# Position transform for five of eight groups, mirrored groups read with negated sine

## The chip, the cores and the metric

One Trainium2 chip, one NeuronCore of it. The metric is the device time of one execution, in microseconds (us); times of several executions are given as their median. A profiled execution has a time of its own.

## The reference

An encoder trunk of two layers on x of 1024 positions and 1024 features, all in float32. Each layer projects the normalised x to 2560 columns, splits them, mixes along the positions in three ways, normalises each group of 64 features, projects back and adds, and then adds a SwiGLU block:

```python
h = rms_norm(x, norm_mix_g[l])
q, k, v, z_b, x_c = jnp.split(h @ w_in[l], splits, axis=-1)
mix_a = neighbourhood_attention(q, k, v, rpb[l])        # 8 heads of 64
mix_b = spatial_gating(z_b, ...)                        # GELU, layer norm, 128 x 128 matrix per head
mix_c = fourier_mix(x_c)                                # 4 groups of 64 channels
mix = head_rms_norm(jnp.concatenate([mix_a, mix_b, mix_c], axis=-1), head_norm_g[l])
x = x + mix @ w_out[l]
h = rms_norm(x, norm_ffn_g[l])
x = x + (jax.nn.silu(h @ w_gate[l]) * (h @ w_up[l])) @ w_down[l]
```

The change is in `fourier_mix`: for each group of 64 channels the real part of the two-dimensional DFT over the 1024 positions and the 64 channels, `jnp.real(jnp.fft.fft2(xf, axes=(1, 3), norm="ortho"))`. Its input is real.

## The kernel before, in words

The kernel is written by hand for each engine: each has its own instruction list in program order, and semaphores order them against each other. TensorE does the products. Large products are split in three (`split3`, L1785 to L1787): high times high, high times low, low times high, in a faster 32-bit format, with moving operands of 512 columns. ScalarE makes the high parts of the weights (`piece_hi`, L743), GpSimd the low parts (`piece_lo`, L655), and SyncE loads the raw weights in pieces of 512 KB (`load_piece`, L438) into twelve slots, each load waiting until TensorE is done with what was in the slot or in its place. Pieces 0 and 1 belong to the projection xc, 2 to 5 to z, 6 to 9 to v, 10 to 13 to q, 14 to 17 to k.

The order of TensorE in a layer is: projection xc, projection z, position transform, projection v, spatial products of the gating (L1910), channel transform, projections q and k, attention, output projection, SwiGLU. A projection (`project`) covers 8 banks of PSUM and 8 blocks of 128 features. It first does blocks 0 to 3 over all banks (three products for each bank and block, in the bank order 4 to 7, 0 to 3) and then blocks 4 to 7 bank by bank. Ahead of its first product into a bank it waits until that bank has been read. It waits for its third and fourth piece ahead of block 4.

The Fourier mixing works on x_c in a layout with the positions in the partitions, 8 tiles of 128. VectorE first makes a DFT of length 8 over the tiles (`fft`, 13 operations). Since the input is real it keeps five real and three imaginary parts, tiles 0 to 4 and 5 to 7 of Z. Then TensorE does the rest of the position transform, `position_dft(f, banks)`, for each block f of 128 features: for each of eight groups a it multiplies Z (stationary, 128 features) with a table TW[:, a] (moving, 256 columns: 128 cosine and 128 sine columns), once for the real part (L1882) and, except for groups 0 and 4, once more for the imaginary part (L1884). Groups 5 to 7 take Z of group 8 - a with a sign that is in their table. The products are in full float32 and not split. The results, 2 x 256 columns in a bank of PSUM, are copied to AB, for f = 0 by ScalarE (L884) and for f = 1 by VectorE (L1273). The counter dft_full rises with every second group.

`channel_dft(f)` (L1891, L1892) then multiplies AB (stationary) with two 128 x 128 matrices BD, cosine and sine, and gives for each group a tile with 128 positions in the partitions. ScalarE copies it to MC (L896). After the norm of the heads, `turn_batch` (L2003) turns the tiles of MB (gating) and MC back into the layout with features in the partitions: a transpose on TensorE with the identity as the moving operand, four tiles to a batch, eight batches, interleaved with the attention's first eight steps. ScalarE (`bt_hi`, L949) and VectorE (L1373) read them out; for MC they write with a step of eight elements, since position a + 8c is in group a.

Around the transform: ScalarE does the GELU of z bank by bank (L879), then the four copies to AB, then the high parts of pieces 7, 8, 14, 15, 9 and 10. GpSimd does the low parts of pieces 7 and 8, then the power for the layer norm of z (L670), then the low parts of 14, 15, 9 and on. VectorE does the statistics of z, the four copies to AB, and the layer norm (L1277 to L1284). SyncE loads the table TW (L482) and the matrices BD (L430) with the layer's first loads, pieces 7 and 8 when the z projection has ended, pieces 14 and 15 (into the place of Z and its inputs) when dft_full has come to 8, and piece 9 when piece 6 has been used. The transform waits for Z, for TW, and for the GELUs of the banks that it writes.

Of the kernel before, what the change touches and what calls it, by code (L numbers as in the profile page):

```python
# [24 lines left out]
ACT = mybir.ActivationFunctionType  # L25
AX_X = mybir.AxisListType.X

P = 128
# [125 lines left out]
def build(nc, x, win, wout, wom, wg, wu, wd, bias, wsp, bsp, lng, lnb, gmix, ghead, gffn, gfin,  # L154
          tw, bd, ident, out):
    ctx = ExitStack()
    with ctx:
        def at(name, kb, shape, dt=F32):
            return nc.alloc_sbuf_tensor_at(name, shape, dt, offset=BASE + int(kb * KB))
# [22 lines left out]
        T = at("dft8_sums", AT["T"], [P, 4, WB])  # L182
        AB = at("dft_t", AT["AB"], [P, 2, 8, 256])
        VB = [at("v_band0", AT["VB0"], [P, 4, WA]), at("v_band1", AT["VB1"], [P, 4, WA])]
        TW = at("twiddle", AT["TW"], [P, 8, 2, 256])
        L = at("logits", AT["L"], [P, 4, NKEY])
# [38 lines left out]
        shared = small[0]  # L225
        BD = keep("channel_dft", [P, 2, P])
        WSP = keep("w_spatial_t", [P, HB, P])
# [192 lines left out]
        def _(sp):  # L420
# [53 lines left out]
            for l in range(DEPTH):  # L474
# [16 lines left out]
                load_piece(l, 8)  # L491
                sp.wait_ge(dft_full, l * 8 + 8)
                load_piece(l, 14)
# [211 lines left out]
        def _(act):  # L705
# [152 lines left out]
            for l in range(DEPTH):  # L858
# [22 lines left out]

                for b in range(4):
                    act.wait_ge(dft_full, l * 8 + b + 1)
                    nc.scalar.activation(AB[:, 0, 2 * b:2 * b + 2, :], B[4 + b][:, :], ACT.Copy).then_inc(ab_act, 1)  # L884
                for p in (7, 8, 14, 15, 9, 10):
# [178 lines left out]
        def _(dve):  # L1064
# [152 lines left out]
            for l in range(DEPTH):  # L1217
# [52 lines left out]

                for b in range(4):
                    dve.wait_ge(dft_full, l * 8 + 4 + b + 1)
                    nc.vector.tensor_copy(AB[:, 1, 2 * b:2 * b + 2, :],  # L1273
                                          B[b][:, :].rearrange("p (a n) -> p a n", a=2)).then_inc(ab_dve, 1)
                dve.wait_ge(ln_rstd, l + 1)
# [479 lines left out]
        def _(pe):  # L1755
# [33 lines left out]
            for l in range(DEPTH):  # L1789
# [85 lines left out]
                def position_dft(f, banks):  # L1875

                    m = slice(f * P, (f + 1) * P)
                    for a in range(8):
                        bank = B[banks + a // 2][:, (a % 2) * 256:(a % 2 + 1) * 256]
                        zr, zi = min(a, 8 - a), 4 + min(a, 8 - a)  # L1880
                        both = a not in (0, 4)
                        mm = nc.tensor.matmul(bank, Z[:, zr, m], TW[:, a, 0, :], start=True, stop=not both)  # L1882
                        if both:
                            mm = nc.tensor.matmul(bank, Z[:, zi, m], TW[:, a, 1, :], start=False, stop=True)  # L1884
                        if a % 2:
                            mm.then_inc(dft_full, 1)

                def channel_dft(f):
                    for a in range(8):
                        bank = B[a // 2][:, (a % 2) * 256 + f * P:(a % 2) * 256 + (f + 1) * P]  # L1890
                        nc.tensor.matmul(bank, AB[:, f, a, 0:P], BD[:, 0, :], start=True, stop=False)  # L1891
                        mm = nc.tensor.matmul(bank, AB[:, f, a, P:2 * P], BD[:, 1, :], start=False, stop=True)  # L1892
                    mm.then_inc(cd_full, 1)
# [8 lines left out]
                position_dft(1, 0)  # L1902
                project(2, lambda n, b: pe.wait_ge(ab_act if n < 4 else ab_dve, l * 4 + n % 4 + 1))

# [8 lines left out]
                pe.wait_ge(v_dve, l * 4 + 4)  # L1913
                pe.wait_ge(ab_dve, l * 4 + 4)
                channel_dft(0)
# [77 lines left out]
                def turn_batch(i):  # L1993

                    b = BATCHES[i]
                    pe.wait_ge(hs_norm, l * 2 + 2)
                    pe.wait_ge(k_raw, l * 8 + 8)
                    if i >= 2:
                        pe.wait_ge(bt_lo, l * 8 + i - 1)
                    src = (MB, MC)[b // 4]  # L2000
                    f, q = divmod(b % 4, 2)
                    for n in range(4):
                        mm = nc.tensor.transpose(B[6 + b % 2][:, n * P:(n + 1) * P],  # L2003
                                                 src[:, 4 * q + n, f * P:(f + 1) * P], IDENT[:, :])
                    mm.then_inc(bt_full, 1)
# [224 lines left out]
def constants():  # L2230

    b = np.arange(P)[:, None, None]
    a = np.arange(8)[None, :, None]
    c = np.arange(P)[None, None, :]
    th = 2 * np.pi * (b * (a + 8 * c) % S) / S
    sign = np.where(np.arange(8) > 4, -1.0, 1.0)[None, :, None]
    tw = np.stack([np.concatenate([np.cos(th), -np.sin(th)], 2),
                   np.concatenate([np.sin(th), np.cos(th)], 2) * sign], 2)
    f = np.arange(P)
    same = f[:, None] // DH == f[None, :] // DH  # L2240
    ph = 2 * np.pi * ((f[:, None] % DH) * (f[None, :] % DH) % DH) / DH
    scale = (S * DH) ** -0.5
    bd = np.stack([np.cos(ph) * same * scale, np.sin(ph) * same * scale], 1)


    return dict(tw=tw.astype(np.float32), bd=bd.astype(np.float32), ident=np.eye(P, dtype=np.float32))
# [51 lines left out]
```

## Time and profile before

| | us |
|---|---|
| median of 3 runs | 2098.77 (2098.16 to 2099.92) |
| profiled execution, its time | 2100.28 |
| its span, first to last instruction | 2098.5 |
| TensorE busy | 2072.3 |
| VectorE busy | 1445.7 |
| ScalarE busy | 835.8 |
| GpSimd busy | 228.9 |
| granted TensorE clock, mean | 0.999 |

PE is TensorE's matmuls, PEld its weight loads, DVE VectorE, ACT ScalarE, POOL GpSimd, SP SyncE. Times in the trace count from the span's start. Busy time of TensorE counts an instruction from its start to its end, although the next one starts before that; the chain of waits gives each instruction only the time until the next one could go on. A wait is put down to what ended last before it.

### The profile page before, as it was taken

Reading aid. Unit: us, or ns where it says so; the run is one execution under the profiler, and the core shown is the slowest. Engines: PE = TensorE matmul, PEld = TensorE weight load, DVE = VectorE, ACT = ScalarE, POOL = GpSimd, SP = SyncE. Lnnn points to the kernel's source line nnn. Section 1 sums busy time; section 2 is a strip of 40 time slices with the busy share of each in tenths; the row PEclk is TensorE's granted clock in tenths of the full one; section 3 lists DMA queues with packets and bytes.
Section 4 is the critical chain, followed back from the end, with each engine's and each line's share of the span. In section 5 each row is a group of like instructions: output and inputs, shape, how many; then the busy total and the mean of one; then the engine's idle time right before and its main releaser. Section 6 shows DMA issues by size and latency. Waiting matters only on the chain.

```text
span 2098.5 us, 27997 instructions
## 1 busy us (share of the span) xinstructions
PE 2072.3 (99%) x10420; PEld 1711.9 (82%) x10420; DVE 1445.7 (69%) x2358; ACT 835.8 (40%) x1466; POOL 228.9 (11%) x103
## 2 busy tenths in 40 slices
PE   8999999999999999999999999999999999999998
PEld 7888778887888888888888887788878888888887
DVE  6414684788977777787843237747888777777877
ACT  5221574453333333444622216734423333334443
POOL 1323024300000000000023310332000000000000
PEclk9999999999999999999999999999999999999999
DMA  5122333314433336633221214431243333384333
GB/s 195 51 91 71 125 118 111 111 61 137 169 101 101 101 102 245 213 96 96 77 89 59 83 60 141 141 131 55 85 165 131 101 106 101 106 290 137 96 100 121
DMA packets 108694, 244.93 MB, mean 117 GB/s; under 512 B 11536, under 2 KB 16528, under 8 KB 108304
## 3 DMA queue, kind: packets, MB, share of 16 engines
q1 hardware_dynamic: 94688, 214.83, 31.8%
q10 hardware_dynamic: 13872, 28.31, 3.8%
q8 instruction: 84, 1.38, 0.3%
q14 instruction: 50, 0.41, 0.1%
HBM read 192.25 MB, written 50.86 MB: 116 GB/s over the span
## 4 chain that ended last, share of the span: by engine, by line
PE 92%; DVE 5%; issue 1%; DMA 1%; ACT 1%; ACTq 0%; POOL 0%; DVEq 0%
PE bank L1785 27%; PE bank L1787 27%; PE bank L1786 27%; PE bank L1966 2%; PE bank L1947 2%; PE bank L1933 2%; DVE s_lo L1179 1%; PE bank L1882 1%; PE bank L1884 0%; DVE t_lo L1447 0%; PE bank L1988 0%; PE bank L1892 0%; PE bank L1891 0%; PE bank L1910 0%; PE bank L1981 0%
## 5 line engine op out<-in xcount | busy, mean ns | idle before, releaser
L1785 PE MATMUL bank<-t_hi,s_hi 128*128 128x512 f32 (+1 forms) x1336 | 517.5, 387 | 3.9 <-DVE hid_g L1560 2.4
L1787 PE MATMUL bank<-t_hi,s_lo 128*128 128x512 f32 (+1 forms) x1336 | 516.4, 387 | 0.0
L1786 PE MATMUL bank<-t_lo,s_hi 128*128 128x512 f32 (+1 forms) x1336 | 516.4, 386 | 0.0
L1785 PEld LDWEIGHTS bank<-t_hi,s_hi 128*128 128x128 f32 x1336 | 250.8, 188 | 57.7 <-DVE hid_g L1560 3.2
L1787 PEld LDWEIGHTS bank<-t_hi,s_lo 128*128 128x128 f32 x1336 | 250.9, 188 | 51.0
L1786 PEld LDWEIGHTS bank<-t_lo,s_hi 128*128 128x128 f32 x1336 | 250.9, 188 | 50.6
L655 POOL TENSOR_TENSOR w_lo<-w_raw,w_hi 128x1024 fp32r<-128x1024 f32 x65 | 167.9, 2594 | 966.2 <-ACT w_hi L743 824.5
L1785 PE MATMUL bank<-b_hi,s_hi 128*128 128x512 f32 x528 | 206.0, 390 | 0.2
L1787 PE MATMUL bank<-b_hi,s_lo 128*128 128x512 f32 x528 | 205.5, 389 | 0.0
L1786 PE MATMUL bank<-b_lo,s_hi 128*128 128x512 f32 x528 | 205.4, 389 | 0.0
L1785 PE MATMUL bank<-h_hi,w_hi 128*128 128x512 f32 x512 | 201.0, 393 | 0.0
L1787 PE MATMUL bank<-h_hi,w_lo 128*128 128x512 f32 x512 | 199.4, 389 | 0.0
L1786 PE MATMUL bank<-h_lo,w_hi 128*128 128x512 f32 x512 | 199.2, 389 | 0.0
L779 ACT ACTIVATE s_hi<-w_u 128x512 fp32r<-128x512 f32 x142 | 89.7, 631 | 222.4 <-PE bank L1787 176.9
L779 ACT ACTIVATE s_hi<-w_down 128x512 fp32r<-128x512 f32 x154 | 97.3, 632 | 198.4 <-PE bank L1787 196.4
L1179 DVE TENSOR_TENSOR s_lo<-w_down,s_hi 128x512 fp32r<-128x512 f32 x154 | 107.7, 700 | 73.6 <-ACT s_hi L779 73.4
L779 ACT ACTIVATE s_hi<-w_g 128x512 fp32r<-128x512 f32 x142 | 89.5, 630 | 163.0 <-PE bank L1787 101.7
L1785 PE MATMUL bank<-w_hi,h_hi 128*128 128x512 f32 (+1 forms) x384 | 137.6, 358 | 8.9 <-DVE h_lo L1074 8.7
L1787 PE MATMUL bank<-w_hi,h_lo 128*128 128x512 f32 (+1 forms) x384 | 136.8, 356 | 0.0
L1786 PE MATMUL bank<-w_lo,h_hi 128*128 128x512 f32 (+1 forms) x384 | 136.8, 356 | 0.0
L743 ACT ACTIVATE w_hi<-w_raw 128x1024 fp32r<-128x1024 f32 x67 | 69.9, 1056 | 133.2 <-DMA w_raw<-in_win 110.0
L1785 PEld LDWEIGHTS bank<-b_hi,s_hi 128*128 128x128 f32 x528 | 99.1, 188 | 21.3 <-issue 0.9
(222 smaller groups left out, 3266.3 us busy)
## 6 DMA issues: line engine op xcount, KB each, us to landing
w_g<-in_wg SPq DMA_DIRECT2D x44, 512.0 KB, 3.6
w_u<-in_wu SPq DMA_DIRECT2D x44, 512.0 KB, 4.5
t_raw<-hidden_t SPq DMA_DIRECT2D x88, 256.0 KB, 2.6
bias<-in_bias SPq DMA_DIRECT2D x24, 768.0 KB, 5.8
w_raw<-in_win SPq DMA_DIRECT2D x34, 512.0 KB, 3.9
t_raw<-hidden_b SPq DMA_DIRECT2D x66, 256.0 KB, 2.6
hidden_b<-hid_g SPq DMA_DIRECT2D x60, 256.0 KB, 2.0
hidden_t<-hid_x SPq DMA_DIRECT2D x44, 256.0 KB, 2.0
```

What stands on the lines that cost most here:

```text
L655: nc.gpsimd.tensor_tensor(WL[s][:, :], WR[s][:, :], WH[s][:, :], ALU.subtract).then_inc(w_ready, 1)
L743: nc.scalar.activation(WH[s][:, :], WR[s][:, :], ACT.Copy).then_inc(w_hi, 1)
L779: nc.scalar.activation(SH[q % W_RING][:, :], weight_block(q), ACT.Copy).then_inc(s_hi, 1)
L1179: nc.vector.tensor_tensor(SL[q % W_RING][:, :], weight_block(q), SH[q % W_RING][:, :], ALU.subtract)\
L1785: nc.tensor.matmul(bank, lh, rh, start=start, stop=False)
L1786: nc.tensor.matmul(bank, lh, rl, start=False, stop=False)
L1787: return nc.tensor.matmul(bank, ll, rh, start=False, stop=stop)
L1882: mm = nc.tensor.matmul(bank, Z[:, zr, m], TW[:, a, 0, :], start=True, stop=not both)
L1933: mm = nc.tensor.matmul(B[e][:, 0:NKEY].rearrange("p (r c) -> p r c", c=KC), qs[hp, c, q0:q0 + P], grid(ks[hp, c, :])[:, 4 * rr:4 * rr + K ...
L1947: mm = nc.tensor.transpose(B[2 + t % 2][:, n * P:(n + 1) * P], L[:, t % 4, n * P:(n + 1) * P], IDENT[:, :])
L1966: mm = nc.tensor.matmul(B[4 + tile % 2][e * DH:(e + 1) * DH, c * P:(c + 1) * P], VB[j % 2][:, rr + n, h * DH:(h + 1) * DH], PT[:, h % 4, n ...
```

## The change

`position_dft` runs for groups 0 to 4 only: 8 calls for each block f and not 14. TW, AB and the copies to AB shrink to five groups (three copies in place of four, the third of 256 columns), and dft_full counts three for each block. `channel_dft` still makes eight tiles; for groups 5 to 7 it reads AB of group 8 - a and takes the sine matrix with the other sign, which is a third matrix of BD. The positions of these three tiles come out in reverse order, and `turn_batch` puts them right by reading the identity backwards (`IDENT[:, ::-1]`). The value projection waits for three copies from each engine and not four.

```diff
--- before.py
+++ after.py
@@ -180,9 +180,9 @@
         Z = at("dft8", AT["Z"], [P, 8, WB])
         EO = at("dft8_even_odd", AT["EO"], [P, 8, WB])
         T = at("dft8_sums", AT["T"], [P, 4, WB])
-        AB = at("dft_t", AT["AB"], [P, 2, 8, 256])
+        AB = at("dft_t", AT["AB"], [P, 2, 5, 256])
         VB = [at("v_band0", AT["VB0"], [P, 4, WA]), at("v_band1", AT["VB1"], [P, 4, WA])]
-        TW = at("twiddle", AT["TW"], [P, 8, 2, 256])
+        TW = at("twiddle", AT["TW"], [P, 5, 2, 256])
         L = at("logits", AT["L"], [P, 4, NKEY])
         OT = at("att_tok", AT["OT"], [P, HA, DH])
         OC = at("att_heads", AT["OT"], [P, NP, P])
@@ -223,7 +223,7 @@
         IDENT = keep("ident", [P, P])
         ONES = keep("ones", [P, P])
         shared = small[0]
-        BD = keep("channel_dft", [P, 2, P])
+        BD = keep("channel_dft", [P, 3, P])
         WSP = keep("w_spatial_t", [P, HB, P])
         LNG = keep("ln_g", [P, WB])
         LNB = keep("ln_b", [P, WB])
@@ -489,7 +489,7 @@
                 sp.wait_ge(acc_full, l * 40 + 16)
                 load_piece(l, 7)
                 load_piece(l, 8)
-                sp.wait_ge(dft_full, l * 8 + 8)
+                sp.wait_ge(dft_full, l * 6 + 6)
                 load_piece(l, 14)
                 load_piece(l, 15)
                 sp.wait_ge(w_used, used_nth(l, 6))
@@ -879,9 +879,11 @@
                     nc.scalar.activation(UV[:, :, b, :], B[b][:, :].rearrange("p (u n) -> p u n", u=2),
                                          ACT.Gelu_apprx_tanh, scale=RT[:, b:b + 1]).then_inc(z_ev, 1)
 
-                for b in range(4):
-                    act.wait_ge(dft_full, l * 8 + b + 1)
-                    nc.scalar.activation(AB[:, 0, 2 * b:2 * b + 2, :], B[4 + b][:, :], ACT.Copy).then_inc(ab_act, 1)
+                for b in range(3):
+                    act.wait_ge(dft_full, l * 6 + b + 1)
+                    a = slice(2 * b, min(2 * b + 2, 5))
+                    nc.scalar.activation(AB[:, 0, a, :], B[4 + b][:, 0:256 * (a.stop - a.start)], ACT.Copy)\
+                        .then_inc(ab_act, 1)
                 for p in (7, 8, 14, 15, 9, 10):
                     piece_hi(l, p)
 
@@ -1268,10 +1270,12 @@
                 dve.wait_ge(ln_stat, l * 16 + 16)
                 nc.vector.tensor_scalar(LR[:, :], MV[:, :, 1], EPS, None, ALU.add).then_inc(ln_var, 1)
 
-                for b in range(4):
-                    dve.wait_ge(dft_full, l * 8 + 4 + b + 1)
-                    nc.vector.tensor_copy(AB[:, 1, 2 * b:2 * b + 2, :],
-                                          B[b][:, :].rearrange("p (a n) -> p a n", a=2)).then_inc(ab_dve, 1)
+                for b in range(3):
+                    dve.wait_ge(dft_full, l * 6 + 3 + b + 1)
+                    a = slice(2 * b, min(2 * b + 2, 5))
+                    nc.vector.tensor_copy(AB[:, 1, a, :],
+                                          B[b][:, 0:256 * (a.stop - a.start)].rearrange("p (a n) -> p a n", n=256))\
+                        .then_inc(ab_dve, 1)
                 dve.wait_ge(ln_rstd, l + 1)
                 for b in range(8):
                     nc.vector.tensor_scalar(UV[:, 1, b, :], UV[:, 1, b, :], MV[:, b, 0:1], LR[:, b:b + 1],
@@ -1875,21 +1879,21 @@
                 def position_dft(f, banks):
 
                     m = slice(f * P, (f + 1) * P)
-                    for a in range(8):
+                    for a in range(5):
                         bank = B[banks + a // 2][:, (a % 2) * 256:(a % 2 + 1) * 256]
-                        zr, zi = min(a, 8 - a), 4 + min(a, 8 - a)
                         both = a not in (0, 4)
-                        mm = nc.tensor.matmul(bank, Z[:, zr, m], TW[:, a, 0, :], start=True, stop=not both)
+                        mm = nc.tensor.matmul(bank, Z[:, a, m], TW[:, a, 0, :], start=True, stop=not both)
                         if both:
-                            mm = nc.tensor.matmul(bank, Z[:, zi, m], TW[:, a, 1, :], start=False, stop=True)
-                        if a % 2:
+                            mm = nc.tensor.matmul(bank, Z[:, 4 + a, m], TW[:, a, 1, :], start=False, stop=True)
+                        if a % 2 or a == 4:
                             mm.then_inc(dft_full, 1)
 
                 def channel_dft(f):
                     for a in range(8):
                         bank = B[a // 2][:, (a % 2) * 256 + f * P:(a % 2) * 256 + (f + 1) * P]
-                        nc.tensor.matmul(bank, AB[:, f, a, 0:P], BD[:, 0, :], start=True, stop=False)
-                        mm = nc.tensor.matmul(bank, AB[:, f, a, P:2 * P], BD[:, 1, :], start=False, stop=True)
+                        n, sine = min(a, 8 - a), 1 if a < 5 else 2
+                        nc.tensor.matmul(bank, AB[:, f, n, 0:P], BD[:, 0, :], start=True, stop=False)
+                        mm = nc.tensor.matmul(bank, AB[:, f, n, P:2 * P], BD[:, sine, :], start=False, stop=True)
                     mm.then_inc(cd_full, 1)
 
                 pe.wait_ge(fft_step, (l + 1) * FFT_STEPS)
@@ -1900,7 +1904,7 @@
                 for b in range(4):
                     pe.wait_ge(z_ev, l * 8 + 4 + b + 1)
                 position_dft(1, 0)
-                project(2, lambda n, b: pe.wait_ge(ab_act if n < 4 else ab_dve, l * 4 + n % 4 + 1))
+                project(2, lambda n, b: pe.wait_ge(ab_act if n < 4 else ab_dve, l * 3 + n % 4 + 1) if n % 4 < 3 else None)
 
 
                 pe.wait_ge(layer_landed, (l + 1) * (7 * 16))
@@ -1911,7 +1915,7 @@
                                      UV[:, 1, :, h * DH:(h + 1) * DH], start=True, stop=True).then_inc(sp_full, 1)
                 pe.wait_ge(v_act, l * 4 + 4)
                 pe.wait_ge(v_dve, l * 4 + 4)
-                pe.wait_ge(ab_dve, l * 4 + 4)
+                pe.wait_ge(ab_dve, l * 3 + 3)
                 channel_dft(0)
                 channel_dft(1)
                 project(3, lambda n, b: pe.wait_ge(mb_made if n < 4 else mc_made, l * 4 + n % 4 + 1))
@@ -2000,8 +2004,11 @@
                     src = (MB, MC)[b // 4]
                     f, q = divmod(b % 4, 2)
                     for n in range(4):
+                        a = 4 * q + n
+
+                        turn = IDENT[:, ::-1] if b >= 4 and a > 4 else IDENT[:, :]
                         mm = nc.tensor.transpose(B[6 + b % 2][:, n * P:(n + 1) * P],
-                                                 src[:, 4 * q + n, f * P:(f + 1) * P], IDENT[:, :])
+                                                 src[:, a, f * P:(f + 1) * P], turn)
                     mm.then_inc(bt_full, 1)
 
                 def out_product(p, k, m, h, bank, start, stop):
@@ -2230,17 +2237,16 @@
 def constants():
 
     b = np.arange(P)[:, None, None]
-    a = np.arange(8)[None, :, None]
+    a = np.arange(5)[None, :, None]
     c = np.arange(P)[None, None, :]
     th = 2 * np.pi * (b * (a + 8 * c) % S) / S
-    sign = np.where(np.arange(8) > 4, -1.0, 1.0)[None, :, None]
     tw = np.stack([np.concatenate([np.cos(th), -np.sin(th)], 2),
-                   np.concatenate([np.sin(th), np.cos(th)], 2) * sign], 2)
+                   np.concatenate([np.sin(th), np.cos(th)], 2)], 2)
     f = np.arange(P)
     same = f[:, None] // DH == f[None, :] // DH
     ph = 2 * np.pi * ((f[:, None] % DH) * (f[None, :] % DH) % DH) / DH
     scale = (S * DH) ** -0.5
-    bd = np.stack([np.cos(ph) * same * scale, np.sin(ph) * same * scale], 1)
+    bd = np.stack([np.cos(ph) * same * scale, np.sin(ph) * same * scale, -np.sin(ph) * same * scale], 1)
 
 
     return dict(tw=tw.astype(np.float32), bd=bd.astype(np.float32), ident=np.eye(P, dtype=np.float32))
```

## Rows read from the trace of the kernel before

**Rows 1.** The page's first part: busy us, share of the span, instructions.

```profile
PE 2072.3 (99%) x10420; PEld 1711.9 (82%) x10420; DVE 1445.7 (69%) x2358; ACT 835.8 (40%) x1466; POOL 228.9 (11%) x103
```

**Rows 2.** The page's chain that ended last: by engine, then by line.

```profile
PE 92%; DVE 5%; issue 1%; DMA 1%; ACT 1%; ACTq 0%; POOL 0%; DVEq 0%
PE bank L1785 27%; PE bank L1787 27%; PE bank L1786 27%; PE bank L1966 2%; PE bank L1947 2%; PE bank L1933 2%; DVE s_lo L1179 1%; PE bank L1882 1%; PE bank L1884 0%; DVE t_lo L1447 0%; PE bank L1988 0%; PE bank L1892 0%; PE bank L1891 0%; PE bank L1910 0%; PE bank L1981 0%
```

**Rows 3.** Waits of PE: us in total, times, longest; whole span.

```profile
PE bank L1785 <- DVE h_lo L1074: 8.7, 1, 8.7
PE bank L1933 <- DVE minus_max L1358: 3.8, 6, 0.7
...
```

**Rows 4.** Groups by line: count, busy us, mean ns, idle before; the position transform.

```profile
L1882 PE MATMUL bank<-twiddle,dft 128*128 128x256 f32 x64 | 17.7, 379 | 0.0
L1884 PE MATMUL bank<-twiddle,dft 128*128 128x256 f32 x48 | 14.3, 379 | 0.0
```

**Rows 5.** Chain in order of time: start us, us, what; both layers' transform.

```profile
81.58 0.86 PE bank L1882 x4
...
93.67 0.23 PE bank L1785
...
1117.61 0.86 PE bank L1882 x4
...
1129.69 0.23 PE bank L1785
```

**Rows 6.** Timeline of PE: start us, us; two z products, the spatial products.

```profile
80.06 0.39 PE L1785 MATMUL bank<-w_hi,h_hi 128*128 128x512 f32 x1
80.29 0.39 PE L1786 MATMUL bank<-w_lo,h_hi 128*128 128x512 f32 x1
...
137.04 3.59 PE L1910 MATMUL bank<-uv_tok,w_spatial_t 128*128 128x512 f32 x8
```

**Rows 7.** Timeline of ACT, DVE and POOL, layer 0, around the transform.

```profile
81.62 0.69 ACT L879 ACTIVATE uv_tok<-bank,rstd_tok 128x512 f32<-128x512 f32 x1 [2.03 <-PE bank L1787]
82.91 0.60 ACT L884 ACTIVATE dft_t<-bank 128x512 f32<-128x512 f32 x1 [0.61 <-PE bank L1884]
...
88.16 1.99 ACT L743 ACTIVATE w_hi<-w_raw 128x1024 fp32r<-128x1024 f32 x2
...
88.96 0.69 DVE L1273 COPY dft_t<-bank 128x512 f32<-128x512 f32 x1 [5.66 <-PE bank L1884]
...
95.59 2.68 DVE L1277 TENSOR_SCALAR uv_tok<-uv_tok,mean_var,ln_rstd 128x256 f32<-128x256 f32 x8 [1.19 <-POOL ln_rstd L670]
...
89.28 4.67 POOL L655 TENSOR_TENSOR w_lo<-w_raw,w_hi 128x1024 fp32r<-128x1024 f32 x2 [22.22 <-ACT w_hi L743]
93.91 1.65 POOL L670 TENSOR_TENSOR ln_rstd<-ln_rstd,minus_half 128x8 f32<-128x8 f32 x1
98.51 8.74 POOL L655 TENSOR_TENSOR w_lo<-w_raw,w_hi 128x1024 fp32r<-128x1024 f32 x2 [2.96 <-ACT w_hi L743]
109.41 2.39 POOL L655 TENSOR_TENSOR w_lo<-w_raw,w_hi 128x1024 fp32r<-128x1024 f32 x1 [2.15 <-ACT w_hi L743]
```

**Rows 8.** Tile w_raw: loads 7 and 8 with their landing, then load 9.

```profile
L438 SPq DMA_DIRECT2D w_raw<-in_win x2: 368/420/471, 81.6 to 82.0; - x2
...
DMA to landing us min/median/max: 3.7/4.2/4.6
...
L438 SPq DMA_DIRECT2D w_raw<-in_win x1: 367/367/367, 104.6 to 104.6; - x1
```

**Rows 9.** DMA issues by line: count, KB each, median us to landing.

```profile
twiddle<-in_tw SPq DMA_DIRECT2D x2, 2048.0 KB, 9.6
```

**Rows 10.** Chain in order of time: the second batch of turn_batch, layer 0.

```profile
238.65 0.44 PE bank L2003 x4
```

**Rows 11.** Timeline of ACT: reading out a batch of MC, then one of MB.

```profile
240.29 1.20 ACT L949 ACTIVATE h_hi<-bank,g_head 128x512 fp32r<-128x512 f32 x1
...
248.16 0.68 ACT L949 ACTIVATE h_hi<-bank,g_head 128x512 fp32r<-128x512 f32 x1
```

## The prediction

> **What bounds the kernel now.** I read the page's totals first. TensorE is busy for 2072.3 us, 99% of the span [rows 1]. Busy time alone does not show that it sets the end, so I went to the chain that ended last: 92% of it is TensorE, and the two lines of the position transform, L1882 and L1884, stand on it by name [rows 2]. What TensorE waited for is short: 8.7 us once, for the first operand, and 3.8 us in six waits for VectorE's softmax maxima in the attention [rows 3]. The same view cut to 78 to 234 us, from the transform to the attention of layer 0, lists no wait. So a microsecond of TensorE work taken away there is a microsecond off the end, unless something that hid behind it becomes late.
>
> **What the transform costs now.** The groups count 64 matmuls on L1882 and 48 on L1884, with a mean of 379 ns [rows 4]. The code makes 32 and 24 calls there (8 and 6 groups, two feature blocks, two layers), so each f32 call is two instructions. The 379 ns are not the price, since instructions overlap; the chain gives the time by which each one holds up the next. There a call takes 0.43 us (0.86 for the first two), and the stage of layer 0 runs from 81.58 to 93.67 us: 12.09 us for its 28 calls, 0.432 a call. Layer 1 has the same, 1117.61 to 1129.69, 12.08 us [rows 5]. By busy time, 48 instructions would be 18.2 us; by the chain, 24 calls are 10.4 us. I take the chain, which counts nothing twice.
>
> The chain has 0.216 us from one 256-column instruction to the next, though the 512-column products just ahead start every 0.23 us (80.06, 80.29) [rows 5, 6]. The Trainium skill, in TensorE: Matmul & The Clock Gate, section "Wait — 56ns, not 53.3ns?", says that a warm matmul holds up the next by its columns over 2.4 GHz and about 2.5 ns more. The 512-column rows agree roughly (the rule gives 216 ns); for 256 columns it gives 109 ns, an estimate by which the sum would be 5.2 us instead of 10.4. The rows decide for the larger value, and the smaller is kept as a rival.
>
> **The change part by part.**
>
> Position transform: a feature block has 8 calls (groups 0 and 4 one each, groups 1 to 3 two each) instead of 14. Two blocks and two layers give 24 calls fewer, 24 x 0.432 = **-10.4 us**, all on TensorE, in a stretch without waits.
>
> Copies of the result (ScalarE for block 0, VectorE for block 1): three instead of four, the third of 256 columns. They take 0.60 and 0.69 us [rows 7] beside TensorE, so their saving is worth nothing by itself. But TensorE comes 5.2 us a layer earlier to what follows, so I checked the cover. The second block's transform writes banks whose last GELU runs from 81.62 to 82.31 us [rows 7]; it would start at 81.58 + 8 x 0.432 = 85.0, 2.7 us later. The value projection would start at 81.58 + 16 x 0.432 = 88.5; ScalarE's last copy can begin after the eighth call, near 85.1, and ends by 86. VectorE's first copy can begin near 86.3 and ends at 87.0; it is needed at the fifth bank, four times three products of 0.227 us after 88.5, at 91.2. The fourth and eighth bank of that list have no wait any more: their copies are gone, and their GELUs were waited for ahead of the transform. All this is zero.
>
> Weight pieces: SyncE issues pieces 7 and 8 when the z projection ends and 14 and 15 when the transform ends, 5.2 us earlier than now. The first two land in 3.7 to 4.6 us from about 81.6 [rows 8]; ScalarE splits both in 1.99 us and GpSimd in 4.67 [rows 7]. ScalarE is done with its copies near 86, so piece 7 is ready near 89.4, and wanted at the third pass of the value projection, 16 x 3 x 0.227 = 10.9 us after 88.5, at 99.4. The tight one is piece 9: issued at 104.6 [rows 8], split by GpSimd from 109.41 to 111.80 [rows 7], wanted after 32 x 3 x 0.227 = 21.8 us of the value projection, at 115.5. That is 3.7 us of cover. Its load is released by that same projection, so it moves with TensorE and the cover stays. Zero, with the first rival as bound.
>
> Layer norm of z: VectorE begins it at 95.59, after GpSimd's power of 93.91 [rows 7], which stands behind pieces 7 and 8 and so moves up by some 2 us, not 5. Its result is first used by the spatial products at 137.04 [rows 6], some 40 us later; 3 us less of cover show nowhere.
>
> Loads: the twiddle table shrinks from 8 to 5 groups, 2048 to 1280 KB. It takes 9.6 us [rows 9], is issued at the layer's start and wanted only at the transform, so this is worth nothing. The channel matrices grow by 64 KB, ahead of the first z pieces on SyncE's queue; at the table's rate that is 0.3 us. TensorE's waits name no weight piece [rows 3], so this too is zero, at most 0.3 in layer 0.
>
> Channel transform: 16 calls a block as before, with other slices and a second sine matrix. Zero.
>
> Turned transposes: the mirrored groups come out with positions in reverse, and 12 transposes (three groups, two blocks, two layers) read the identity backwards as their moving operand. No row of before has an operand read backwards. Four forward ones take 0.44 us on the chain, 0.11 each [rows 10]. Lower end: 0 us; a gain is excluded, since columns and weights stay the same. Upper end: the nearest rows with a step other than one are ScalarE's writes of the same stage, 1.20 us with a step of eight elements and 0.68 in a row [rows 11], a factor of 1.76; on 12 x 0.11 us that is +1.0 us. I take 0, since a backward read stays among neighbouring words and the strided row is another engine's, and keep 1.0 for the range.
>
> **Sum.** -10.4 us. The profiled execution took 2100.28 us, its span of 2098.5 and 1.8 around it; it would take 2089.9 with a span of 2088.1. The runs shown have a median of 2098.77, 1.5 under the profiled one, so I forecast 2088.4.
>
> **Rivals.**
>
> Late weights: if GpSimd's row of splits did not move up at all, piece 9 would be ready at 111.8 as now and wanted at 115.5 - 5.2 = 110.3. TensorE would wait 1.5 us a layer, 3.0 in all: 2091.4. For it: GpSimd is in a row of splits there, two of which took 8.74 us beside VectorE's norm [rows 7], and the norm will lie later among them. Against it: the projection itself releases the load.
>
> Half price: if what is taken out were worth only its columns at the rate of the 512-column rows, 48 x 0.227 / 2 = 5.4 us, the time is 2093.3. This is the rival to which the rule above leads. For it: the products around it stream at that rate. Against it: the chain's spacing, equal in 56 calls [rows 5].
>
> Backward reads moderately dear: with three times 0.11 us more each, 12 x 0.33 = 4.0 us: 2092.4. Part would hide where TensorE waits for VectorE at the attention's start [rows 3].
>
> Slower: the same place, with a backward read that breaks the stream. It eats the whole gain from 10.4 / 12 = 0.86 us more on each transpose, eight times its present 0.11. At 1.5 us each, +18.0 - 10.4, it is 2106.4. For it: no row shows such a read. Against it: a step of eight costs ScalarE a factor of 1.76 only [rows 11].
>
> **How the numbers follow.** Forecast 0.83, late weights 0.05, dear reads 0.06, half price 0.02, slower 0.02, and 0.02 for a loss that I did not find and that gives most of the gain back. A measurement can tell about 0.2% from no change, 4.2 us, so faster means below 2094.6. Of the dear reads a third would cost over 0.5 us more each and cross that line. Faster: 0.83 + 0.05 + 0.04 + 0.02 = 0.94; same: 0.02 + 0.02 = 0.04; slower 0.02. The range: 2088.4 with 1.0 us for the reads and 1.2 us for the scatter of medians (the three runs lie 0.6 under to 1.2 over theirs) ends at 2090.6, and with half of the 0.3 us of the loads at 2090.8; below, 1.2 us of scatter gives 2087.2. It leaves out the other cases, 0.17.
>
> **What would show it.** Right: on the chain the transform of each layer lasts 6.9 us, 16 calls of 0.43; the value projection follows at once; no wait of TensorE between it and the attention; four transposes still take 0.44 us; VectorE's first copy comes near 86.3 us. Wrong: a wait of TensorE for GpSimd's low parts near 110 us (late weights), longer transposes in the second and fourth batch of the attention (dear reads), or a stage as short as forecast and a span that fell by less (a cover that I missed).

## The result and the profile after

| | before, us | after, us |
|---|---|---|
| median of 5 runs | 2098.77 (2098.04 to 2099.92) | 2087.45 (2087.06 to 2088.26) |
| profiled execution | 2100.28 | 2087.66 |
| its span | 2098.5 | 2085.9 |

The ratio is 0.9944, with a 95% interval of 0.9933 to 0.9954. The change is worth 11.3 us in the medians and 12.6 us between the two spans, where 10.4 was forecast. The median lies 0.95 us under the forecast of 2088.4, at the lower edge of its range (2087.2); by the ratio it is 2098.77 x 0.9944 = 2087.0, just outside.

The first thing to look at is the stage that was changed, in the chain in order of time of the kernel after (start, us, what), for both layers:

```profile
81.67 0.86 PE bank L1885 x4
82.54 0.43 PE bank L1887 x2
...
84.69 1.29 PE bank L1885 x6
...
88.58 0.23 PE bank L1789
...
1111.78 0.86 PE bank L1885 x4
```

It begins at 81.67 and the value projection at 88.58: 6.91 us for 16 calls, 0.432 each, against 12.09 for 28 in [rows 5]. So 5.18 us a layer went, 10.4 in both, as forecast. The six in a row at 84.69 are the end of the first block (group 4, one call) and the beginning of the second (group 0 and the real part of group 1): there is no gap between the blocks.

Next the timelines of ScalarE, VectorE and GpSimd behind it, which answer to [rows 7]:

```profile
81.71 0.69 ACT L879 ACTIVATE uv_tok<-bank,rstd_tok 128x512 f32<-128x512 f32 x1 [2.03 <-PE bank L1791]
85.54 1.06 ACT L743 ACTIVATE w_hi<-w_raw 128x1024 fp32r<-128x1024 f32 x1
...
86.46 0.69 DVE L1276 COPY dft_t<-bank 128x512 f32<-128x512 f32 x1 [3.07 <-PE bank L1887]
93.03 6.92 DVE L1281 TENSOR_SCALAR uv_tok<-uv_tok,mean_var,ln_rstd 128x256 f32<-128x256 f32 x8 [3.83 <-POOL ln_rstd L670]
99.99 2.29 DVE L1284 TENSOR_TENSOR uv_tok<-uv_tok,ln_g 128x2048 f32<-128x2048 f32 x1
...
86.67 4.72 POOL L655 TENSOR_TENSOR w_lo<-w_raw,w_hi 128x1024 fp32r<-128x1024 f32 x2 [19.53 <-ACT w_hi L743]
91.35 1.65 POOL L670 TENSOR_TENSOR ln_rstd<-ln_rstd,minus_half 128x8 f32<-128x8 f32 x1
93.39 4.80 POOL L655 TENSOR_TENSOR w_lo<-w_raw,w_hi 128x1024 fp32r<-128x1024 f32 x2 [0.39 <-ACT w_hi L743]
104.28 2.59 POOL L655 TENSOR_TENSOR w_lo<-w_raw,w_hi 128x1024 fp32r<-128x1024 f32 x1 [6.09 <-ACT w_hi L743]
```

VectorE's first copy comes at 86.46 (86.3 forecast), GpSimd's power 2.56 us earlier than before. Piece 9 is ready at 106.87 and wanted 21.8 us after 88.58, at 110.4: 3.5 us of cover, where the prediction had 3.7. The view of waits, cut to 78 to 229 us, is empty for TensorE. The turned transposes cost nothing, in the chain (four of them, three read backwards) and in the groups:

```profile
233.56 0.44 PE bank L2010 x4
```

```profile
L2010 PE MATMUL bank<-ident,xc_tok 128*128 128x128 f32 x32 | 4.9, 274 | 0.3
```

So the stage gave what it was to give, and something else gave about 1 us in the medians and 2 in the spans. TensorE's waits show where. After:

```profile
PE bank L1937 <- DVE minus_max L1362: 3.7, 6, 0.7
PE bank L1789 <- DVE hid_g L1564: 0.7, 2, 0.4
PE bank L1789 <- DVE hid_ag L1564: 0.5, 2, 0.3
```

and before, of the same view:

```profile
PE bank L1785 <- DVE hid_g L1560: 2.4, 2, 2.1
PE bank L1785 <- DVE hid_ag L1560: 0.6, 2, 0.3
PE bank L1785 <- DVE hid_u4u L1560: 0.4, 1, 0.4
```

These are waits in the SwiGLU, some 400 us behind the change: TensorE waits for a bank until VectorE has added it to one of the tiles hid_g, hid_ag and hid_u4u. Between the two executions the same TensorE instruction is 5.1 us earlier after the transform of layer 0 and 5.8 us earlier behind 485.57; in layer 1 the difference grows from 11.1 to 12.7 us at 1525.99. The timelines of VectorE name what ended its idle time just ahead of the first place, before and then after:

```profile
484.23 0.69 DVE L1155 TENSOR_TENSOR w_g<-w_g 128x512 f32<-128x512 f32 x1 [3.16 <-DMA w_g<-in_wg]
```

```profile
478.42 0.69 DVE L1157 TENSOR_TENSOR w_g<-w_g 128x512 f32<-128x512 f32 x1 [2.48 <-DMA w_g<-in_wg]
```

VectorE waits for a load of w_g (the second block of pair 1, which TensorE's progress releases), and the combination on which TensorE waits is queued behind. The load took 4.3 us before and 3.6 after; its counterpart of w_u in layer 1 took 6.0 and 4.5. The chain that ended last goes through these loads, so that a later landing is a later end. Before, both layers:

```profile
479.89 4.31 DMA w_g<-in_wg
...
1517.15 6.04 DMA w_u<-in_wu
```

After, layer 0:

```profile
474.77 3.62 DMA w_g<-in_wg
```

The DMA view, cut to the time of the loads, has a queue before that it lacks after. Before, 479.8 to 485.7 us (packets, MB, share; then KB and us to landing):

```profile
q1 hardware_dynamic: 288, 1.05, 54.3%
q8 instruction: 1, 0.02, 1.0%
...
w_g<-in_wg SPq DMA_DIRECT2D x1, 512.0 KB, 4.3
w_u<-in_wu SPq DMA_DIRECT2D x1, 512.0 KB, 4.6
```

After, 474.7 to 480.2 us:

```profile
q1 hardware_dynamic: 288, 1.05, 59.8%
...
w_g<-in_wg SPq DMA_DIRECT2D x1, 512.0 KB, 3.6
w_u<-in_wu SPq DMA_DIRECT2D x1, 512.0 KB, 4.2
```

A packet of the queue q8, 16 KB that fetch instructions, lies in the loads before and not after. The page counts 84 such packets, 1.38 MB, for 21,629 instructions of TensorE in the trace (10,420 matmuls, as many weight loads, 789 of the sequencer): 64 bytes for each. So I take q8 to be TensorE's own instruction stream, 256 instructions a packet, and the 12 calls a layer that went took 48 instructions with them, which moves every later packet against the program. That it is TensorE's stream is borne out below, where instructions added to TensorE alone move these packets.

### The profile page after: what moved, and what is told of

It is laid out like the page before. It is cut to its first block, busy times and chain, and to the rows that moved or that the text cites. A ratio compares the mean times of both kernels' runs of the same rounds, so it can differ in the third digit from the quotient of the medians.

```text
span 2085.9 us, 27897 instructions
## 1 busy us (share of the span) xinstructions
PE 2062.2 (99%) x10372; PEld 1703.3 (82%) x10372; DVE 1447.4 (69%) x2356; ACT 834.5 (40%) x1464; POOL 222.1 (11%) x103
## 3 DMA queue, kind: packets, MB, share of 16 engines
q8 instruction: 84, 1.38, 0.3%
## 4 chain that ended last, share of the span: by engine, by line
PE 92%; DVE 5%; issue 1%; ACT 1%; DMA 1%; ACTq 0%; POOL 0%; DVEq 0%
PE bank L1789 28%; PE bank L1791 27%; PE bank L1790 27%; PE bank L1970 2%; PE bank L1951 2%; PE bank L1937 2%; DVE s_lo L1181 1%; DVE t_lo L1451 0%; PE bank L1992 0%; PE bank L1885 0%; DMA w_g<-in_wg 0%; PE bank L1896 0%; PE bank L1895 0%; PE bank L1914 0%; PE bank L1985 0%
## 5 line engine op out<-in xcount | busy, mean ns | idle before, releaser
L655 POOL TENSOR_TENSOR w_lo<-w_raw,w_hi 128x1024 fp32r<-128x1024 f32 x65 | 161.2, 2490 | 962.0 <-ACT w_hi L743 820.2
```

The lines of the kernel that those rows point to most:

```text
L655: nc.gpsimd.tensor_tensor(WL[s][:, :], WR[s][:, :], WH[s][:, :], ALU.subtract).then_inc(w_ready, 1)
```

## The experiments

Three jobs, each on one chip and with its own runs of the kernel before. I started with two theories: A, the rest is chance in the landing of these loads; B, the change has a second effect. Theory C, the packet, came out of the first job.

**The kernel before again.** No edit.

> The kernel before, unchanged. Theory A: the change is worth its 24 calls, 10.4 us, and the rest of the measured difference (about 1 us in the medians, 2 us between the two profiled executions) is chance: in the profiled execution before, the second loads of w_g and w_u for pair 1 of the SwiGLU landed in 4.31 us (layer 0) and 6.04 us (layer 1), against 3.62 and 4.46 in the one after. Then this run has the time of the kernel before within 0.5 us, and in its profile these landings are not the same again. Theory B: the change has a second effect, worth about 1 us, beside its calls. Then the landings of 4.3 and 6.0 us come back here.

Measured 2099.06 us; the kernel before had 2099.37 in this job (27 runs), ratio 0.9998 (0.9989 to 1.0007). The landing of 4.3 us came back as 4.45, the one of 6.0 as 4.67, both with the packet in them. The 4.45 speaks against A. Of the 6.04, most of the excess did not come back: the longest of TensorE's waits for hid_g, 2.1 us in the first profile of this kernel, is 0.7 here, with the packet in the load both times (3.1 us behind its issue then, 1.6 here).

```profile
PE bank L1785 <- DVE hid_g L1560: 1.0, 2, 0.7
```

**The changed kernel again.** No edit.

> The changed kernel, unchanged. Both theories expect 2087 to 2088.5 us. Theory A expects that its landings in the SwiGLU vary too, so that now and then a wait of 0.5 to 2 us of TensorE for VectorE's hid_g shows up in its profile; theory B expects landings of 3.6 and 4.5 us again.

2087.21 us, ratio 0.9941 (0.9927 to 0.9955). Landings 3.48 and 3.74 us, no packet. For B.

**The calls put back.** Everything else stays as changed:

```diff
                     m = slice(f * P, (f + 1) * P)
+                    for a in (1, 2, 3):
+                        bank = B[banks + 3][:, (a % 2) * 256:(a % 2 + 1) * 256]
+                        nc.tensor.matmul(bank, Z[:, a, m], TW[:, a, 0, :], start=True, stop=False)
+                        nc.tensor.matmul(bank, Z[:, 4 + a, m], TW[:, a, 1, :], start=False, stop=True)
                     for a in range(5):
```

> The changed kernel with six calls a block put back into the position transform: groups 1 to 3 are done once more, ahead of the others, into the bank that has no copy. All else stays as in the changed kernel, tables, copies, turned transposes and waits too. Both theories: 24 calls of 0.432 us, 10.4 us over the changed kernel; if a call were worth only its columns at the rate of the 512-column products, 5.4 us. Theory A: no difference to the kernel before, within 0.5 us. Theory B: about 1 us under the kernel before, since the second effect stays.

2099.47 us, ratio 1.000 (0.9991 to 1.0009): 12.3 us over the changed kernel of the same job, and nothing is left of the gain. This fits neither form of B that I had written: the second effect goes away with the calls. It hangs on the 24 calls, but not on their time alone, of which the chain again has 0.43 us each. The packet is back in both loads (landings 4.61 and 4.74).

**The tables alone.**

```diff
-        TW = at("twiddle", AT["TW"], [P, 8, 2, 256])
+        TW = at("twiddle", AT["TW"], [P, 5, 2, 256])
...
-                        mm = nc.tensor.matmul(bank, Z[:, zr, m], TW[:, a, 0, :], start=True, stop=not both)
+                        mm = nc.tensor.matmul(bank, Z[:, zr, m], TW[:, min(a, 8 - a), 0, :], start=True, stop=not both)
```

> The kernel before with the small twiddle table (five groups, 1280 KB) and three channel matrices, and all 28 calls of a layer; groups 5 to 7 read the tables of their mirrored groups and so lose the sign of their imaginary part. Theory A: 0, within 0.5 us of the kernel before. Theory B, if the second effect is that of the smaller load: 1 us under the kernel before.

2099.53 us, ratio 1.000 (0.9991 to 1.0008). The smaller load is worth nothing, as forecast.

**Every transpose backwards.**

```diff
-                        turn = IDENT[:, ::-1] if b >= 4 and a > 4 else IDENT[:, :]
+                        turn = IDENT[:, ::-1]
```

and the same in the three other places that transpose.

> The changed kernel with every transpose (softmax weights, heads, tokens, batches: 576 of them) reading the identity backwards; positions and features of the mixing come out in reverse, so the result is another one. If a backward read costs what a forward one does: 0, within 0.5 us of the changed kernel, and 0.11 us from one transpose to the next in the chain. If it costs 0.01 us more each: +5.8 us; with the factor of 1.76 of the strided row, +48 us.

2087.40 us, ratio 0.9940 (0.9928 to 0.9953), and the groups keep their means to within a nanosecond: 280 ns for the 384 transposes of the softmax weights, as before. 576 backward reads cost nothing that can be measured. That settles both rivals that rest on them.

**The changed kernel, filled up.** Instructions that do nothing take the place of those removed, in number:

```diff
                             if k == 0:
                                 bank_free(n, b)
+                            elif g == 2:
+                                pe.sem_inc(pe_passed, 1)
                             mm = product(k, b)
...
                         for k in range(4, KT_D):
+                            if g == 2 and k < 7:
+                                pe.sem_inc(pe_passed, 1)
                             mm = product(k, b)
```

> The changed kernel with 48 more instructions of TensorE's queue a layer in the value projection, each only raising a counter that nobody reads; they take the place of the 48 that the change removed a layer, in number and not in time. Theory C: in the programs with 28 calls a packet that fetches TensorE's instructions (16 KB, some 1 us) falls into the second loads of w_g and w_u for pair 1 of the SwiGLU in both layers and makes them 0.5 to 1.5 us later, which TensorE waits out; with 12 calls fewer a layer the packet has moved behind or between them. It expects the packet back in these loads, landings of w_g near 4.4 us in layer 0 and of w_u near 4.7 to 6 us in layer 1, and 1 to 1.7 us more than the changed kernel. Theory A (chance) and the theory that the calls alone are worth 12 us: 0, within 0.4 us; if the added instructions themselves held TensorE up, the value projection would be longer, by up to 48 x 0.05 = 2.4 us a layer, and the chain would show it there.

2090.91 us (2088.6 to 2091.3), ratio 0.9956 (0.9943 to 0.9968), 3.5 us over the changed kernel with all its transposes backwards in the same job, and no run of the one lies within the runs of the other. The packet is back. DMA view of this run, 475.3 to 481.5 us:

```profile
q1 hardware_dynamic: 288, 1.05, 54.0%
q8 instruction: 1, 0.02, 0.9%
...
w_g<-in_wg SPq DMA_DIRECT2D x1, 512.0 KB, 4.9
w_u<-in_wu SPq DMA_DIRECT2D x1, 512.0 KB, 4.9
```

and so are the waits, 3.1 us on the three names together, where the changed kernel has 1.2:

```profile
PE bank L1790 <- DVE hid_g L1565: 1.5, 2, 1.2
...
PE bank L1790 <- DVE hid_u4u L1565: 1.0, 1, 1.0
PE bank L1790 <- DVE hid_ag L1565: 0.6, 2, 0.3
PE bank L1790 <- POOL w_lo L656: 0.3, 1, 0.3
```

The first three lines are the places of the kernel before. Between the profiled executions of the changed kernel and of this one the spans differ by 3.2 us: TensorE is 0.5 us later already at the start of the transform (82.21 and 81.67), loses 1.3 us more at the load in layer 0, 0.6 at 1429.89 in a wait for a weight piece (the last line), which I did not follow, and 0.8 at the load in layer 1. So some 2 us stand at the packet's loads. The loss of 3.5 us is more than the 1 to 1.7 expected, and the rest of it is not shown to come from the packet. The added instructions cost nothing where they stand: from the transform to the load in layer 0 the lag stays at 0.5 us.

**The kernel before, filled up.** The same added lines.

> The kernel before with the same 48 more instructions a layer. Theory C: the packet comes some 5 us earlier in the program of layer 0 and 10 us earlier in layer 1, so the second load of w_g in layer 0 is free of it (3.5 us) and the one of w_u in layer 1 too: 0.7 to 1.7 us faster than the kernel before, though it does more. The other theories: no faster than before.

2098.19 us, 1.5 under the kernel before of the same job; the interval of the ratio, 0.9993 (0.9984 to 1.0002), does not exclude no change, though all eleven runs (2097.11 to 2098.83) lie under all fifteen of the kernel before (2098.93 to 2101.56). The profile shows the difference. The packet ends at 480.8, half a microsecond into the load of w_g issued at 480.2, which lands in 3.53 us; in layer 1 it is ahead of both loads, and w_u lands in 4.29.

**Three calls a block.**

```diff
-                    for a in range(5):
+                    for a in (1, 3, 4):
...
-                        both = a not in (0, 4)
+                        both = False
```

> The changed kernel with three of the eight calls a block (the real parts of groups 1, 3 and 4 alone; the rest of the position transform is left out and the copies take what the banks hold). 20 calls of 0.432 us fewer, -8.6 us against the changed kernel, if the weights, copies and norm behind the transform still have cover 4.3 us a layer earlier. The rival of late weights: TensorE waits for GpSimd's low parts in the value projection, and up to the whole 8.6 us is lost again.

2078.90 us, 8.5 under the changed kernel with all its transposes backwards in the same job. 8.6 was expected. The chain has the rest of the stage at the same price, and the value projection right behind:

```profile
80.83 2.59 PE bank L1885 x12
83.42 0.23 PE bank L1789
```

2.59 us for six calls is 0.432 each. TensorE has no wait from 78 to 226 us here either. The weights keep their cover even 4.3 us a layer earlier.

**The changed kernel, filled up twice.** The same lines for `g in (2, 3)`.

> The changed kernel with some 94 more instructions of TensorE's queue a layer, 47 in the value projection as in the run with one filling and 47 in the projection of q. Theory C: the packet moves on, in front of the second loads of w_g and w_u in layer 0 and far in front in layer 1, these loads land in 3.5 to 3.7 and 4.2 to 4.7 us again, and the time falls back to that of the changed kernel, 2087 to 2088.5 us, below that with half the filling (2090.9). If the added instructions themselves were what cost 3.5 us there, twice the filling costs twice as much: 2094.

2087.93 us (2087.42 to 2087.98), ratio 0.9946 (0.9932 to 0.9959). Twice the filling costs some half a microsecond by the medians (the changed kernel had 2087.2 to 2087.5 in other jobs) and nothing by the spans (2085.8 and 2085.9), where half of it cost 3.5 us. The edit adds 96 instructions a layer; by the trace TensorE has 94 more, and 47 more with one filling. In the trace the packet now ends at 475.15, half a microsecond into the load of w_g, and lies 4 us ahead in layer 1. DMA view, 474.7 to 480.3 us:

```profile
q1 hardware_dynamic: 288, 1.05, 55.4%
...
w_g<-in_wg SPq DMA_DIRECT2D x1, 512.0 KB, 3.7
w_u<-in_wu SPq DMA_DIRECT2D x1, 512.0 KB, 4.4
```

**The kernel before, filled up twice.**

> The kernel before with the same 94 more instructions a layer. Theory C: the packet is out of these loads in both layers, 1 to 1.7 us faster than the kernel before. If the added instructions themselves cost: slower than the kernel before by up to 7 us.

2098.09 us, 1.4 under the kernel before of the same job, ratio 0.9994 (0.9985 to 1.0003), which with overlapping runs is no difference that stands alone; no packet in the loads, landings 3.66 and 4.69.

All programs together, by the packet (us to landing of w_g in layer 0 and of w_u in layer 1, and TensorE's waits for hid_g, hid_u4u and hid_ag together, us; each from one profiled execution):

| program | packet in the loads | w_g | w_u | waits | median |
|---|---|---|---|---|---|
| before | yes | 4.31 | 6.04 | 3.4 | 2098.77 |
| before again | yes | 4.45 | 4.67 | 2.2 | 2099.06 |
| calls back | yes | 4.61 | 4.74 | 2.3 | 2099.47 |
| tables alone | yes | 4.40 | 5.11 | 2.6 | 2099.53 |
| changed, filled | yes | 4.90 | 5.21 | 3.1 | 2090.91 |
| before, filled | hardly | 3.53 | 4.29 | 1.4 | 2098.19 |
| before, filled twice | no | 3.66 | 4.69 | 1.7 | 2098.09 |
| changed | no | 3.62 | 4.46 | 1.2 | 2087.45 |
| changed again | no | 3.48 | 3.74 | 1.0 | 2087.21 |
| changed, all backward | no | 3.65 | 4.23 | 1.3 | 2087.40 |
| changed, filled twice | hardly | 3.66 | 4.58 | 1.6 | 2087.93 |
| three calls | no | 3.48 | 4.67 | 1.9 | 2078.90 |

The landings of w_g and the waits fall apart into two groups by the packet, the waits with a mean of 2.7 us with it and 1.4 without. The landings of w_u do not (4.67 and 4.74 with it, 4.67 and 4.69 without), so the effect is clear in layer 0 and of open size in layer 1.

Between programs without the packet, 28 calls and 16 calls a layer are 2098.1 and 2087.5 us apart: 10.6, and 10.8 and 10.2 within the two jobs that have both. That is the price of the calls. Between the programs of 28 calls with it (mean 2099.2) and without lies 1.1 us, and 1.4 to 1.5 us within a job. These differences are near the scatter: the kernel before has medians of 2098.8 to 2099.7 in the four jobs, and TensorE's wait for its first operand alone lasts 8.3 to 9.6 us in these executions, whatever the program.

## Why the prediction was right or wrong

**The transform, right.** 24 calls at 0.432 us from the chain, not the 18.2 us of busy time and not 5.4 us by the rate of the 512-column products. The stage went from 12.09 to 6.91 us in each layer, and with 20 more calls removed it followed again at 0.432. The rule of the Trainium skill (TensorE: Matmul & The Clock Gate, section "Wait — 56ns, not 53.3ns?"), by which I estimated 109 ns for an instruction, and so 0.218 us for a call, does not give the price of these full f32 operands: the trace has twice that in every stage measured.

**Copies, weights, norm, loads, right.** Nothing became late. Late weights as a rival fall with the run of three calls a block. GpSimd's power moved up by 2.56 us, where "some 2 us, not 5" was said.

**Turned transposes, right at the value taken.** The upper end of 1.0 us, from ScalarE's strided writes, was too cautious: 576 backward reads cost nothing measurable. The range carried it on the side on which nothing happened.

**The step that failed** is the sum, "-10.4 us" and no more, with zero for every part beside the calls: a call was costed as time on TensorE alone. The 48 instructions a layer that went are also 3 KB of TensorE's instruction stream. Their absence moved a packet of 16 KB out of two loads on which TensorE hangs in the SwiGLU, and gave another 1 to 2 us (1.1 to 1.5 by the programs of 28 calls, 1.3 by the means of the waits). Of the 2.2 us by which the two spans differ beyond the calls, more than a microsecond stands at the load in layer 1 and did not come back when the kernel before was run again. The prediction looked for what comes too late behind the transform and looked only as far as the attention; it had no term for what shifts further on, and none of its signs of being wrong was a span that fell by more. The wait was in its own view: the line after the two that [rows 3] shows is the 2.4 us for hid_g printed above. Its lower end allowed 1.2 us for scatter alone, and so it was at its edge. The direction and the main term stand.

**The rivals.** None came in. Half price fell by the stage itself, dear and broken backward reads by the run with all of them backward.

## What to carry to other kernels

Where TensorE is the bound, price a removed matmul by the time to the next start in the chain and not by its busy time, and then check the cover of what now comes earlier. A remainder of a microsecond in a far stage is worth a look at the DMA view of that stage: a program with more or fewer instructions fetches them at other places. To tell such an effect from the work itself, fill up the number of instructions without filling up the time, by two different amounts.

## What the runs showed of the hardware that was not expected

- Packets that fetch TensorE's instructions (16 KB, 0.9 to 2.0 us each) stand in the DMA view beside the data. In a pair of 512 KB loads the first landed 0.7 to 1.4 us later with one, at 4.3 to 4.9 us instead of 3.5 to 3.7. Not every load with a packet in it is late: of the other loads of w_g in the kernel before, those issued at 506.73 and 1632.55 have one and land in 3.57 and 3.67 us. How the packet holds the load up inside the DMA engines, no view shows.
- Instructions that do nothing changed a kernel's time and moved that packet: 48 a layer cost the changed kernel 3.5 us, some 2 of them at the packet's loads, and 96 some half a microsecond. The kernel before ran 1.5 and 1.4 us lower with them, clear of its own runs only with 48.
- VectorE and GpSimd slowed each other here where they overlapped, and the schedule decided which lost more. After, VectorE's eight operations of the norm took 6.92 us beside two splits that kept their 4.80. Before, the eight took 2.68 with GpSimd idle, and then the same two splits took 8.74 [rows 7] beside the norm's last operations, of which the very last (L1284 before) took 4.37, against 2.29 after. Neither was on the path.
